# Four whole loads for the first two modulation vectors, two vectors summed beside the first projections, one behind the last expert tile

## The edit

The first two vectors are read in four loads of 2 MB into four buffers of their own, each with whole rows of 4 KB, and begin ahead of x and without a wait; they start from a product and not from a cleared buffer, and their biases are added later as columns. VectorE takes two of the four before it normalises x. gt1 and sc2 are read in eight loads of 1 MB, two rows of 4 KB to a partition, and summed while the first projections run; two of these loads stand behind the second and third piece of w_in. sh2 is summed in the attention units 3 to 6. gt2 is read into the weight ring behind the last expert's weights and summed and added up after the last tile's activations are split. The bias band is written to DRAM in 16 copies and not 128, and read back in eight loads. In the expert stage ScalarE computes silu(1.702 gate) in place of the sigmoid, GpSimd multiplies once, and the split of the turned activations divides by 1.702.

```diff
--- before
+++ after
...
           w_gate_up, b_gate_up, w_down, b_down, g_final, onehot, masks, out):
-    band_dram = nc.dram_tensor("band_dram", (12, P, BAND), F32, kind="Internal").ap()
+    band_dram = nc.dram_tensor("band_dram", (12, COPIES, BAND), F32, kind="Internal").ap()
     h2_dram = nc.dram_tensor("h2_dram", (T, D), F32, kind="Internal").ap()
...
                "gt1": at("GT1", 196, [P, D]), "gt2": at("GT2", 200, [P, D])}
-        MB = at("MB", 96, [P, 2, C, 512])
+        MBC = [at(f"MBC{n}", 96 + 16 * n, [P, C // 2, D]) for n in range(4)]
+        MBR = [at(f"MBR{n}", kb, [P, 2, D]) for n, kb in enumerate((0, 8, 96, 104, 112, 120))]
         QKT = at("QKT", 128, [P, 13, T])
...
         out_v = out[0].rearrange("(t p) d -> p t d", p=P)
-        wmod_v = w_mod[0].rearrange("(p k) (v h n) -> v h p k n", p=P, v=6, h=2)
+        wmod_v = w_mod[0].rearrange("(p h k) (v n) -> v h p k n", p=P, h=2, v=6)
+        wrows_v = w_mod[0].rearrange("(p h k) (v n) -> v h p k n", p=P, h=4, v=6)
+        MBL = [at(f"MBL{n}", 16 + 8 * n, [P, 2, D]) for n in range(4)]
         wquarter_v = w_mod[0].rearrange("(p k) (v q n) -> v q p k n", p=P, v=6, q=4)
...
         def _(sp):
-            sp.dma_start(cT, col8(c[0])).then_inc(c_in, 16)
+            sp.dma_start(cT, col8(c[0])).then_inc(c_first, 16)
+            def mod_chunk(n):
+                sp.dma_start(MBC[n][:], wmod_v[SUMS[n // 2][0], n % 2]).then_inc(mod_in[n], 16)
+            mod_chunk(0)
+            mod_chunk(1)
+            sp.dma_start(X[:], x_v).then_inc(x_in, 16)
+            mod_chunk(2)
+            mod_chunk(3)
             sp.dma_start(gmixc, col8(g_mix[0])).then_inc(c_in, 16)
-            sp.dma_start(X[:], x_v).then_inc(x_in, 16)
+            for v, bias in ((0, BSH), (1, BSC)):
+                sp.dma_start(bias, col8(b_mod[0][v * D:(v + 1) * D])).then_inc(c_in, 16)
             sp.wait_ge(zeroed, 1)
-            for v, buf in SUMS:
+            for v, buf in SUMS[2:]:
                 sp.dma_start(buf[0:1, :], bmod_v[v]).then_inc(mod_bias, 16)
-            def mod_chunk(n):
-                b = n % 2
-                if n >= 2:
-                    sp.wait_ge(mod_used, n - 1)
-                sp.dma_start(MB[:, b], wmod_v[SUMS[n // 2][0], n % 2]).then_inc(mod_in[b], 16)
-            for n in range(4):
-                mod_chunk(n)
-            for part in range(3):
+            def load_w_in(part):
                 sp.dma_start(WIN[part][:], w_in[0].rearrange("(p k) n -> p k n", p=P)[:, :, part * PIECE:(part + 1) * PIECE]
                              ).then_inc(win_in[part], 16)
+            def early_rows(n):
+                sp.dma_start(MBR[n % 6][:], wrows_v[SUMS[2 + n // 4][0], n % 4]).then_inc(early_in[n % 6], 16)
+            load_w_in(0)
+            sp.wait_ge(xn_ready, NT)
+            early_rows(0)
+            early_rows(1)
+            sp.wait_ge(mod_used, 2)
+            for n in range(2, 6):
+                early_rows(n)
+            load_w_in(1)
+            load_w_in(2)
+            for n in (6, 7):
+                sp.wait_ge(mod_used, 4 + n - 5)
+                early_rows(n)
             sp.dma_start(ggrc, g_group[0].rearrange("(k p) -> p k", p=P), allow_slow_non_contiguous=True).then_inc(misc_in, 16)
...
             sp.wait_ge(turned, C)
-            sp.dma_start(BT[:], bass.AP(band_dram.tensor, P - 1, [[BAND - 1, P], [P * BAND, 12], [1, 256]])).then_inc(band_in, 16)
+            for p0 in range(0, P, COPIES):
+                sp.dma_start(BT[p0:p0 + COPIES], bass.AP(band_dram.tensor, P - 1 - p0, [[BAND - 1, COPIES], [COPIES * BAND, 12], [1, 256]])
+                             ).then_inc(band_in, 16)
             sp.wait_ge(q_kept, kept_by(("qk", 8)))
...
             sp.wait_ge(proj_done, JOBS.index(("qk", 3)) + 1)
-            for n in range(16):
+            for n in range(4):
                 if n >= 2:
-                    sp.wait_ge(mod_used, 4 + n - 1)
-                sp.dma_start(MB2[:, n % 2], wquarter_v[SUMS[2 + n // 4][0], n % 4]).then_inc(row_in[n % 2], 16)
+                    sp.wait_ge(mod_used, 12 + n - 1)
+                sp.dma_start(MB2[:, n % 2], wquarter_v[SUMS[4 + n // 4][0], n % 4]).then_inc(row_in[n % 2], 16)
             sp.wait_ge(proj_done, len(JOBS))
...
                 load_dn(e, (GU + q) % RING, q)
+            for n in range(4):
+                sp.wait_ge(lo_done, i * CHUNKS + (CHUNKS + n - RING + 1))
+                sp.dma_start(MBL[n][:], wrows_v[SUMS[5][0], n]).then_inc(late_in[n], 16)
             sp.wait_ge(pe_chunk, last_tile * CHUNKS + CHUNKS)
...
                 for h in range(2):
-                    mm = pe.matmul(PS[:, 6 + h, :], ONES[:], ROW[ROWS[r][0]][:, h * 512:(h + 1) * 512],
+                    mm = pe.matmul(PS[:, (6 if r < 3 else 2) + h, :], ONES[:], ROW[ROWS[r][0]][:, h * 512:(h + 1) * 512],
                                    start=True, stop=True)
...
                     project(jobs[1])
-                if 11 <= u < 15:
+                if 11 <= u < 14:
                     row_total(u - 11)
                 if u == 15:
-                    pe.wait_ge(rows_kept, 4)
+                    pe.wait_ge(rows_kept, 3)
                     group_sum(0, 6)
...
                 dn_chunk(i * CHUNKS + (GU + q), q)
+            pe.wait_ge(gate_ready, i + 1)
+            row_total(3)
...
             act.wait_ge(band_kept, 1)
-            act.dma_start(band_dram, BANDS[:].unsqueeze(1).broadcast_to([12, P, BAND])).then_inc(band_out, 16)
+            act.dma_start(band_dram, BANDS[:].unsqueeze(1).broadcast_to([12, COPIES, BAND])).then_inc(band_out, 16)
...
                 act.wait_ge(gate_ready, n)
-                act.activation(SG[:], GC[:], ACT.Sigmoid, scale=ALPHA).then_inc(sig_ready, 1)
+                act.activation(SG[:], GC[:], ACT.Silu, scale=ALPHA).then_inc(sig_ready, 1)
...
                 act.wait_ge(act_turned, n)
-                act.activation(AH[:].rearrange("p j m -> p (j m)"), PSF[:, 0:D], ACT.Copy).then_inc(ah_ready, 1)
+                act.activation(AH[:].rearrange("p j m -> p (j m)"), PSF[:, 0:D], ACT.Copy, scale=1.0 / ALPHA
+                               ).then_inc(ah_ready, 1)
...
-            rows_normed(1, 1, 2, X, XN)
+            def add_cols(n):
+                buf = SUMS[n // 2][1]
+                v.wait_ge(mod_in[n], 16)
+                for j in range(C // 2):
+                    kk = n % 2 * (C // 2) + j
+                    if kk == 0:
+                        last = v.tensor_scalar(buf[:], MBC[n][:, j, :], cS[:, 0:1], None, ALU.mult)
+                    else:
+                        last = v.scalar_tensor_tensor(out=buf[:], in0=MBC[n][:, j, :], scalar=cS[:, kk:kk + 1],
+                                                      in1=buf[:], op0=ALU.mult, op1=ALU.add)
+                    if j < C // 2 - 1:
+                        step(last)
+                last.then_inc(mod_used, 1)
+                v.wait_ge(mod_used, n + 1)
+                if n % 2:
+                    v.sem_inc(summed, 1)
+            def add_rows(n):
+                buf = SUMS[2 + n // 4][1]
+                v.wait_ge(early_in[n % 6], 16 * (n // 6 + 1))
+                v.wait_ge(mod_bias, 16 * len(ROWS))
+                for j in range(2):
+                    kk = n % 4 * 2 + j
+                    last = v.scalar_tensor_tensor(out=buf[:], in0=MBR[n % 6][:, j, :], scalar=cS[:, kk:kk + 1],
+                                                  in1=buf[:], op0=ALU.mult, op1=ALU.add)
+                    if j < 1:
+                        step(last)
+                last.then_inc(mod_used, 1)
+                v.wait_ge(mod_used, 4 + n + 1)
+                if n % 4 == 3:
+                    v.sem_inc(summed, 1)
...
-                m = n - 4
-                vec, part, width = (n // 2, n % 2, 512) if n < 4 else (2 + m // 4, m % 4, 256)
+                m = n - 12
+                vec, part, width = 4 + m // 4, m % 4, 256
                 buf = SUMS[vec][1][:, part * width:(part + 1) * width]
-                w = (MB if n < 4 else MB2)[:, n % 2]
-                v.wait_ge((mod_in if n < 4 else row_in)[n % 2], 16 * ((n if n < 4 else m) // 2 + 1))
-                v.wait_ge(mod_bias, 16 * len(SUMS))
-                v.wait_ge(c_silu, 1)
+                w = MB2[:, n % 2]
+                v.wait_ge(row_in[n % 2], 16 * (m // 2 + 1))
+                v.wait_ge(mod_bias, 16 * len(ROWS))
                 for k in range(C):
...
-            for n in range(4):
-                add_chunk(n)
+            v.wait_ge(c_silu, 1)
+            add_cols(0)
+            add_cols(1)
+            rows_normed(1, 1, 2, X, XN)
+            add_cols(2)
+            add_cols(3)
             v.wait_ge(totals, 1)
-            v.tensor_copy(SH1, PS[:, 7, C:2 * C])
-            step(v.scalar_tensor_tensor(out=G1, in0=PS[:, 7, 0:C], scalar=1.0, in1=gmixc, op0=ALU.add, op1=ALU.mult))
+            v.wait_ge(c_in, 48)
+            v.tensor_tensor(SH1, PS[:, 7, C:2 * C], BSH, ALU.add)
```

(54 more changed lines are left out.)

## The computation

```python
def reference(x, c, w_in, w_out, g_norm_mix, g_norm_ffn, g_group, w_mod, b_mod, ...):   # x 512 x 1024
    c_act = silu(c)
    mod = c_act @ w_mod + b_mod                       # w_mod 1024 x 6144
    sh1, sc1, gt1, sh2, sc2, gt2 = split(mod, 6)
    h = rms_norm(x, g_norm_mix) * (1 + sc1) + sh1
    x = x + gt1 * token_mixer(h, w_in, w_out, ...)    # 16 heads of three kinds, then one projection
    h = rms_norm(x, g_norm_ffn) * (1 + sc2) + sh2
    x = x + gt2 * moe_ffn(h, ...)                     # top 4 of 32 experts
    return rms_norm(x, g_final)

# in moe_ffn, for each expert
    gate = minimum(gu[:, :D_FF], 7.0)
    up = clip(gu[:, D_FF:], -7.0, 7.0)
    act = (up + 1.0) * gate * sigmoid(1.702 * gate)
    return act @ w_down[e] + b_down[e]
```

## Baseline

| | before |
|---|---|
| median of 3 runs | 1754.85 us (1752.81 to 1754.91) |
| the profiled execution: time, span | 1753.17 us, 1751.5 us |
| TensorE matmul busy | 1545.3 us (88%) |
| VectorE busy | 1407.5 us (80%) |
| ScalarE busy | 988.4 us (56%) |
| GpSimd busy | 655.5 us (37%) |
| chain that ended last | TensorE 83%, VectorE 8%, DMA 3%, ScalarE 2% |
| moved by DMA | 499.44 MB, mean 285 GB/s |

### Profiler output for the unedited kernel

The page is one execution under the profiler, slowest core; times in us unless marked ns, Lnnn a source line. Parts: engine busy times, 40 slices in busy tenths (PEclk is TensorE's granted clock), DMA queues, the critical chain, the costliest instruction groups (busy, mean ns, idle before and its releaser), DMA issues.

```text
span 1751.5 us, 20017 instructions
## 1 busy us (share of the span) xinstructions
PE 1545.3 (88%) x6670; PEld 1198.1 (68%) x6670; DVE 1407.5 (80%) x1051; ACT 988.4 (56%) x777; POOL 655.5 (37%) x311
## 2 busy tenths in 40 slices
PE   2499878679638999999999999999999999999981
PEld 1345544344437888888888888888888888888861
DVE  3412556666557999999999999999999999999983
ACT  1032221230026777777777777777777777777751
POOL 1000000010022455545554455545554455545552
PEclk7599888889759999999999999999999999999996
DMA  8901222422428899999999999999999999999963
GB/s 220 328 7 48 96 96 96 147 62 101 168 107 298 331 378 365 361 376 384 363 376 372 386 386 368 360 374 381 366 369 362 386 377 366 363 379 380 372 230 120
DMA packets 117766, 499.44 MB, mean 285 GB/s; under 512 B 12350, under 2 KB 31978, under 8 KB 83888
## 3 DMA queue, kind: packets, MB, share of 16 engines
q1 hardware_dynamic: 105772, 468.41, 68.7%
q0 software_dynamic: 10304, 28.33, 6.7%
q10 hardware_dynamic: 1668, 2.43, 1.0%
HBM read 481.82 MB, written 26.48 MB: 290 GB/s over the span
## 4 chain that ended last, share of the span: by engine, by line
PE 83%; DVE 8%; DMA 3%; ACT 2%; issue 2%; POOL 1%; POOLq 0%; SPq 0%; DVEq 0%; ACTq 0%
PE PS L677 41%; PE PS L689 20%; PE PS L481 4%; PE PS L635 3%; PE PS L487 2%; DMA MB<-in_w_mod 2%; PE PS L534 2%; PE PS L668 2%; PE PS L696 2%; PE PS L710 2%; DVE GT L980 1%; PE PS L576 1%; PE PS L546 1%; PE PS L703 1%; DVE WL L1233 1%
## 5 line engine op out<-in xcount | busy, mean ns | idle before, releaser
L1233 DVE TENSOR_TENSOR WL<-RINGB,WH 128x2048 fp32r<-128x2048 f32 x396 | 995.4, 2551 | 56.8 <-ACT WH L886 52.4
L886 ACT ACTIVATE WH<-RINGB 128x2048 fp32r<-128x2048 f32 x396 | 756.0, 1918 | 308.3 <-PE PS L677 208.9
L677 PE MATMUL PS<-WH,XH 128*128 128x512 f32 x1056 | 416.1, 394 | 7.9 <-DVE XL L1252 7.9
L677 PE MATMUL PS<-WL,XH 128*128 128x512 f32 x1056 | 413.1, 391 | 0.0
L677 PE MATMUL PS<-WH,XL 128*128 128x512 f32 x1056 | 412.4, 391 | 0.0
L1390 POOL TENSOR_TENSOR UC<-UC,GC 128x1024 f32<-128x1024 f32 x33 | 144.5, 4379 | 473.3 <-DVE UC L1242 473.3
L677 PEld LDWEIGHTS PS<-WH,XH 128*128 128x128 f32 x1056 | 199.4, 189 | 48.9 <-issue 5.8
L677 PEld LDWEIGHTS PS<-WL,XH 128*128 128x128 f32 x1056 | 199.2, 189 | 42.3
L677 PEld LDWEIGHTS PS<-WH,XL 128*128 128x128 f32 x1056 | 199.4, 189 | 40.7
L689 PE MATMUL PS<-WH,AH 128*128 128x512 f32 x528 | 209.3, 396 | 5.9 <-DVE AL L1247 5.9
L689 PE MATMUL PS<-WH,AL 128*128 128x512 f32 x528 | 206.5, 391 | 0.0
(11 more groups left out here) (247 smaller groups left out, 1559.6 us busy)
## 6 DMA issues: line engine op xcount, KB each, us to landing
RINGB<-in_w_gate_up SPq DMA_DIRECT2D x264, 1024.0 KB, 9.4
RINGB<-in_w_down SPq DMA_DIRECT2D x132, 1024.0 KB, 9.9
MB<-in_w_mod SPq DMA_DIRECT2D x16, 1024.0 KB, 5.2
WIN<-in_w_in SPq DMA_DIRECT2D x3, 3072.0 KB, 28.2
MB<-in_w_mod SPq DMA_DIRECT2D x4, 2048.0 KB, 21.5
WOUT<-in_w_out SPq DMA_DIRECT2D x1, 4096.0 KB, 12.4
acc<-ZERO POOLq DMA_DIRECT2D x1, 2560.0 KB, 18.2
band_dram<-BANDS ACTq DMA_DIRECT2D x1, 2304.0 KB
```

The lines of the kernel that those rows point to most:

```text
L677: mm = pe.matmul(PS[:, 2 + g, :], xs[:, k, :], ws[:, b, g * 512:(g + 1) * 512], start=(k == 0 and n == 0), stop=False, skip_group_check=True)
L886: act.activation(WH[:, b, :], RINGB[:, slot, :], ACT.Copy).then_inc(hi_done, 1)
L1233: v.tensor_tensor(WL[:, b, :], RINGB[:, slot, :], WH[:, b, :].bitcast(F32), ALU.subtract).then_inc(lo_done, 1)
```

## Measured

The edit saved 3.5% of the run time.

The kernel after the change takes 1692.33 us (median of 4 runs, 1691.7 to 1694.91), the kernel before beside it 1753.96 us. The ratio is 0.9652, 95% interval 0.9635 to 0.9668.

The account below looks back on a forecast made before the run. The prediction took the start (w_mod loads), attention (TensorE waiting for VectorE's sums) and the tail as bounds, with the expert loop TensorE's alone. Its terms, 17 + 28 + 3 + 2 = 50 us, gave 1705 us, within 1690 to 1720.

Parts of the forecast that it names:

- The start, first step: Start: x and four loads in by about 33 us, first projection begins near 50 us in place of 74.89, 24 us earlier.
- The start, second step: Before attention unit 0: 28 MB, sinks and band take some 90 us at 350 GB/s; 17 of 24 us are left.
- Attention: Attention units: sums fall from 65 to 16 us; 22 us of waits plus about 10 of clock, less 4, give 28.
- One row total less in the units 11 to 14: Attention units 11 to 14: one row total less gives 3 us.
- A rival: Attention, from a follow-up run: much gain came from 12 MB of loads leaving; under 20 us come back; no chance given.
- The tail: Behind the last tile: gt2's sums and total fit in, 0 us; shorter GpSimd work brings the last split some 2 us earlier.
- The slow end: gt2 late holds the tail by 15 us, unit 0 past 108 us, attention bound by TensorE's order: about 1765 us.
- The expert loop: Expert loop between attention and tail: TensorE's alone, so one GpSimd multiply less gives nothing there.

## Afterwards

### Why the prediction was right, and which terms were off

The prediction gave 1705 us: 17 us from the start, 28 from attention, 3 from one row total less, 2 from the tail. The kernel took 1692.33 us, 61.6 us less than before. The main cause is that VectorE's sums left attention, where TensorE waited for them and then ran at its lower clock: the stretch from attention unit 0 to unit 12 became 34.8 us shorter, and with passes of the same size put back alone the kernel took 1728.23 us, 35.9 us more. The second cause is the start, where unit 0 moved 24.8 us; 16.2 of these came from freeing the first loads of w_mod of the bias band's 128 copies, as with 16 copies alone the kernel before took 16.0 us less (1737.59 us). By the two traces the terms measured 24.8 for the start, 34.8 for attention, a loss of 1.1 for the row totals and 2.1 for the tail. The start and attention gave 14.6 us more than forecast and the row totals 4.1 less, so the range was met by terms of the right kind, two of them too small and one wrong.

**The start, first step: projection 24 us earlier.** Right. It began at 49.06 us in place of 74.89. The reading that the band held the third load (25.93 us for 2 MB) was right too: with 16 copies alone it took 8.9 us. Of the 24.8 us by which attention unit 0 moved (108.21 to 83.37 us), 16.2 come with the band alone. The other 8.6 belong to the loads that start at once, in buffers of their own, and to the order of the sums; that share is a difference of two runs and was not tried by itself. The new kernel with 128 copies again took 12.8 us more (1705.17 us), but by another path: VectorE may overwrite the band's tables only when the band has left for DRAM, and it waited 18.55 us for that, a wait that the prediction did not weigh.

**The start, second step: 7 of the 24 us are lost again, as 28 MB must land before unit 0.** This step failed in its size. I put the queues at 350 GB/s; they moved 419, 413 and 421 GB/s in the first three full stretches. The last piece of sc2 was there at 77.35 us, VectorE waited 1.10 us for it, and between projection and unit 0 only 1.0 us was lost. (28 MB at 350 GB/s are 80 us; the sinks and the band, which the 90 us of the prediction count in, did not hold unit 0: its score matmuls waited for VectorE's copy behind the last sum of sc2.) The rate of 392 GB/s in the trace before was the better guide than my discount on it. The path was right all the same, and it has next to no slack: in the profiles of four other versions whose start is the same, VectorE waited 1.79 to 3.87 us for that piece and unit 0 began at 83.73 to 86.50 us, and in three of them TensorE ran low behind the wait (its first score matmuls took 6.5 to 7.8 us in place of 4.03). The Trainium skill's page "DMA: Bandwidth & Descriptors", section "Where 436 GB/s comes from", holds that the memory side, some 358 GB/s for a core, binds transfers between HBM and SBUF and that 435 GB/s is the ceiling of the fabric; beside them it sets a measured 425 GB/s. The trace differs from the first and agrees with the other two: 16 us at 421 GB/s, with one core at work.

**Attention: 28 us, as 18 of waiting and 10 of clock.** The mechanism was right in both halves and each was some 3 us too small. In place of the five waits that the old trace shows (6.54, 6.41, 4.93, 5.99 and 4.95 us), the new one has 2.50, 2.37 and three times about 0.87: 21.3 us less. For the clock's half, five junk matmuls were put into each wait of the kernel that has the sums put back. They change nothing but that TensorE is busy, and attention between the same instructions became 13.1 us shorter, at a granted clock of 0.97 in place of 0.86 (the whole kernel 15.1 us, 1713.11 against 1728.23, a part of which arose ahead of them). I had counted the eight score matmuls alone, and set both of their forms against 1.75 us, where the one of 4.60 us takes 2.39 at the full clock; the projection behind them ran low as well (9.42 us before, 7.13 after). A rival, that attention gained by the 12 MB of loads that left it, is excluded: with passes and no loads the stretch took 166.83 us, against 167.84 in the kernel before.

**One row total less in the units 11 to 14: 3 us.** Wrong. From the transposes of unit 12 to the output projection the time went from 51.21 to 52.34 us. The total that left unit 14 took 1.88 us and had stood where TensorE must wait for ScalarE's copy: it waits 1.42 us there now. An instruction that filled a wait gives back only what it took beyond the wait. In this trace the clock was also low in unit 12 (its transposes took 2.40 us in place of 1.31); in the run with 128 copies, where it was not, the same stretch took 50.21 us, 1.0 us less than before.

**The tail: gt2 hidden, 2 us from the shorter GpSimd work.** Right. The tail is 2.1 us shorter. gt2's eight passes ended at 1653.06 us, before the last down projection did, and the new vector was ready at 1658.25 us, 9.4 us before the rows that it multiplies. TensorE waits 4.61 us for the last split in place of 5.90, and the 48 matmuls behind it take 12.52 us in place of 13.46. With sigmoid and two multiplies put back they took 5.91 and 13.42 us again, and the tail 67.74 us in place of 65.76. The kernel took 1.9 us more, which its spread covers, so this term rests on the traces. The slow end that the prediction feared (gt2 late by 15 us, unit 0 past 108 us) did not come, and its 1765 us are not added up from terms: 15 us on the time before would be about 1770.

**The expert loop gives nothing.** Right: 1281.77 us against 1281.92, though VectorE's split of the weights fell from 2551 to 2376 ns on average. TensorE holds the loop.

### What to carry to other kernels

Where an engine off the critical path makes TensorE wait a few microseconds again and again, count the wait twice: the matmuls behind it can run at the lower clock, and here that was 13 of 34 us. A transfer that is small in bytes can cost the large loads beside it far more than its share (a write of 2.25 MB in 1,536 packets cost 16 us), so compare a stretch's DMA share with its GB/s. Before moving bytes ahead of a deadline, take the rate of an undisturbed stretch of the trace as it is (392 GB/s here, where 350 was assumed and 413 to 421 came). Before counting an instruction that goes as a gain, look whether its engine has to wait at that place anyway.

### What the runs showed of the hardware

- Loads with rows of 4 KB (w_mod, x) and 3 KB (w_in) ran at 413 to 421 GB/s for over 40 us. In the kernel before and its version with 16 copies, with rows of 2 KB (w_mod) and 3 KB (w_in), the undisturbed stretches had 392 and 397 GB/s. These stretches differ in more than the rows, so the row length is not shown to be the cause.
- The write of 2.25 MB from 12 partitions, with 128 copies of 1,536 bytes from each, took 37.19 us beside the loads. The Trainium skill's page "DMA: Bandwidth & Descriptors", section "Rules for kernel authors", says that an outermost dimension of fewer than 16 keeps a DMA to that many engines at most. The write's is 12. No run here tells whether that, the short packets or the few source partitions made it slow.
- The same wait of 2.37 us in attention was followed by the lower clock in one kernel (score matmuls 3.32 us) and by the full one in another (1.75 us).
- The granted clock was 0.50 and 0.56 of full (the lower level, 1.2 GHz, and a mixture with 2.4 GHz) in the stretches from 36 to 52 us of the two kernels, where TensorE was busy for 3.7 and 10.6 of 16 us. Ten float32 matmuls of 128x512 took 8.85 us at full clock; each counts as two in the trace.
